# One row instead of a 128-row sum of later keys, and the value products of two heads side by side in the array

## The chip, the cores and the metric

The kernel runs on one core of a Trainium2 chip. The metric is device time in microseconds (us). A core has a matrix engine (TensorE, PE in the profile; its weight loads are PEld), a vector engine (VectorE, DVE), a scalar engine (ScalarE, ACT), a general engine (GpSimd, POOL) and a sync engine (SP) that here starts DMAs. Each engine works off its own list of instructions in order; semaphores make one engine wait for another. Matmuls write into PSUM, eight banks of 128 partitions by 512 numbers.

## The reference, cut to what matters

One layer with two branches over 1024 prompt frames and 8 x 16 sample frames. The branch that the change touches is stick-breaking attention, 8 heads of 64:

```
z = q . k / 8                               # scores, keys s before query t only
log_fail = log_sigmoid(-z)                  # = -softplus(z)
after = sum of log_fail over the keys between s and t
a = exp(log_sigmoid(z) + after)
o = sum over s of a * v
```

So the weight of a key needs a sum of softplus over all later keys of the query. The other branch (HGRN2, a gated recurrence), the sample frames, the gates, two output projections and the norms make up the rest.

## The kernel before, in words

All matrix products of the projections are split into a high and a low float32r part: `product` (L603) issues one third of a window of 384 tokens, 8 matmuls of 128x384; this is called a piece below. The layer is worked off for four pairs of heads (p = 0 to 3). For each pair there is a stretch B (prompt attention, with the projection windows of the recurrence spread between its steps) and a stretch A (recurrence and samples, with the next pair's windows). The change is in B.

B has 27 steps n = 0 to 26. `STEPS` lists 24 score tiles: two query blocks of 512 (wd = 0, 1), for each the key tiles of 128 keys from the last (j = 4 wd + 3) down to 0, and for each key tile both heads h. `tile_rank` q is the tile's place in its query block, 0 being the last keys. Tiles on the diagonal (q = 0 to 3) have 128, 256, 384 and 512 query columns, later ones 512 (`first_col`). In step n each engine does, in this order:

- PE: the two score products of tile n into bank `Z[n % 3]` (L685, L686); half of the step's pieces; the log weights of tile n-2, added into the same bank as its scores (L699): minus the triangular sum of its softplus in a high and a low part (SPH, SPL), and minus a matrix of ones times the sum over all later tiles of that head (SUM, or its parts SUH and SUL); the other pieces; the value product of tile n-3 (L739), a float32 product with `v_nat` for all 128 columns of both heads, head 0 into bank `OB`, head 1 into `XB`.
- ACT: exp and ln of the scores of tile n (L1116, L1118), exp of the log weights of tile n-2 (`Aw`, L1126), and what belongs to a projection window (for the forget gate three operations in a row).
- DVE: softplus of tile n (L1370, on the diagonal L1374 too), its high and low part (L1381, L1383), for q > 1 the high and low part of the sum (L1389, L1391); then scans, copies and the splitting of the next weights (L1244, L1246).
- POOL: the causal mask on `Aw` (L1678) and the sum SUM = SUM + softplus (L1670), 128 rows.

With three score banks the scores of tile n may be written when tile n-3 is done: PE waits in front of them for the weights of tile n-3 (semaphore s_a, printed as "weights"). The lists of before and after are written out by hand; no scheduler moves anything.

At the end of the kernel the outputs of three windows w are scaled and added to the residual: six of eight rows by DVE (L1614, L1619), two by POOL (L1724, L1726), when ACT has made the window's scale `yrs` (L1220).

## Time and profile before

| what | value |
|---|---|
| median of 3 runs | 1157.36 us (1157.12 to 1159.33) |
| profiled execution | 1159.81 us, its span 1158.0 us |
| busy share PE, PEld, DVE, ACT, POOL | 96, 90, 64, 40, 24% |
| chain that ended last, by engine | PE 88%, DVE 6%, ACT 2% |
| stretch B of pair 0 | 83.7 to 175.2 us |

The page gives for each engine its busy time; since matmuls overlap, the distance between the starts of two matmuls says what one costs in a stream, not its duration. The chain that ended last lies on PE for nearly nine tenths of the span.

### The profile page before, as it was taken

What the parts mean: (1) busy time and instruction counts of PE and PEld (TensorE: products, weight loads), DVE (VectorE), ACT (ScalarE), POOL (GpSimd) and SP (SyncE); (2) the same over time, 40 slices, a digit from 0 to 9 for tenths busy, and PEclk for the clock granted to TensorE, in tenths of its full rate; (3) what the DMA queues carried; (4) which work ended last, traced back from release to release, by engine and by line L of the source; (5) the groups of instructions that cost most, each with busy time, mean ns of one, the idle gap of its engine ahead of it and who ended that gap; (6) DMA issues with size and microseconds to landing.
All of it is one profiled execution on the core that took longest, in us unless ns stands there. A gap on an engine that the chain in (4) does not pass through costs nothing.

```text
span 1158.0 us, 17212 instructions
## 1 busy us (share of the span) xinstructions
PE 1109.8 (96%) x6486; PEld 1039.7 (90%) x6486; DVE 739.9 (64%) x1347; ACT 466.6 (40%) x923; POOL 278.6 (24%) x306
## 2 busy tenths in 40 slices
PE   3999999999999999999999999999999999999994
PEld 2899988999988999988999987999999999999993
DVE  7747986787986787986787995764332312352228
ACT  4345544155544155543146545346022232242221
POOL 2113422213422213422114422110211100121225
PEclk9999999999999999999999999999999999999997
DMA  6023021115021115021115021205111111111144
GB/s 241 19 71 117 19 91 55 39 46 164 19 92 55 40 39 171 20 91 55 39 40 171 19 91 55 101 19 179 56 37 37 54 39 37 43 49 37 38 182 163
DMA packets 41458, 84.89 MB, mean 73 GB/s; under 512 B 2080, under 2 KB 22176, under 8 KB 41248
## 3 DMA queue, kind: packets, MB, share of 16 engines
q1 hardware_dynamic: 40800, 81.43, 21.6%
q10 hardware_dynamic: 576, 2.36, 0.6%
q8 instruction: 52, 0.85, 0.3%
q14 instruction: 30, 0.25, 0.1%
HBM read 67.27 MB, written 16.52 MB: 72 GB/s over the span
## 4 chain that ended last, share of the span: by engine, by line
PE 88%; DVE 6%; ACT 2%; DMA 1%; issue 1%; SPq 0%; DVEq 0%; ACTq 0%
PE bank L623 56%; PE bank L909 9%; PE bank L699 5%; PE bank L739 5%; PE bank L832 2%; PE bank L855 2%; PE bank L686 2%; PE bank L685 2%; DVE xw L1344 1%; DVE imaskL L1303 1%; DVE yb L1614 1%; PE bank L873 1%; PE bank L783 1%; PE bank L761 1%; DVE St L1530 1%
## 5 line engine op out<-in xcount | busy, mean ns | idle before, releaser
L623 PE MATMUL bank<-xl,wh 128*128 128x384 f32 x1344 | 459.0, 342 | 6.7 <-DVE xl L1340 6.7
L623 PE MATMUL bank<-xh,wh 128*128 128x384 f32 x1344 | 454.9, 338 | 4.3 <-ACT xh L1090 3.5
L623 PE MATMUL bank<-xh,wl 128*128 128x384 f32 x1344 | 456.7, 340 | 0.0
L623 PEld LDWEIGHTS bank<-xl,wh 128*128 128x128 f32 x1344 | 253.5, 189 | 14.3 <-DVE xl L1340 8.1
L623 PEld LDWEIGHTS bank<-xh,wh 128*128 128x128 f32 x1344 | 253.8, 189 | 13.5 <-issue 10.6
L623 PEld LDWEIGHTS bank<-xh,wl 128*128 128x128 f32 x1344 | 253.9, 189 | 7.9 <-issue 4.2
L1244 DVE CAST wh<-wr 128x1024 fp32r<-128x1024 f32 x64 | 51.1, 798 | 102.3 <-PE bank L623 102.3
L1034 ACT ACTIVATE slot<-bank,ngate 128x384 f32<-128x384 f32 x48 | 27.7, 578 | 190.7 <-PE bank L623 188.0
L1701 POOL TENSOR_TENSOR imaskH<-i_nat,k 128x512 fp32r<-128x512 f32 (+1 forms) x36 | 50.5, 1407 | 188.1 <-PE bank L832 188.1
L1246 DVE TENSOR_TENSOR wl<-wr,wh 128x1024 fp32r<-128x1024 f32 x64 | 93.1, 1454 | 2.2
L1713 POOL TENSOR_TENSOR slot<-slot,slot 128x384 f32<-128x384 f32 x24 | 32.7, 1364 | 241.0 <-DVE slot L1579 240.8
L1116 ACT ACTIVATE E<-bank 128x512 f32<-128x512 f32 (+3 forms) x96 | 46.9, 489 | 96.6 <-PE bank L686 96.4
L739 PE MATMUL bank<-Aw,v_nat 128*128 128x512 f32 (+3 forms) x192 | 77.4, 484 | 0.0
L1578 DVE TENSOR_TENSOR slot<-bank,slot 128x384 f32<-128x384 f32 x24 | 13.4, 557 | 100.2 <-PE bank L909 100.2
L1670 POOL TENSOR_TENSOR SUM<-SUM,E 128x512 f32<-128x512 f32 (+3 forms) x64 | 60.2, 941 | 60.5 <-DVE SUL L1391 43.8
L1370 DVE SCALAR_TENSOR_TENSOR E<-E,bank 128x512 f32<-128x512 f32 (+3 forms) x96 | 52.6, 548 | 33.9 <-ACT E L1118 33.8
L909 PE MATMUL bank<-gl,wh 128*128 128x384 f32 x192 | 65.0, 339 | 0.0
L909 PE MATMUL bank<-gh,wh 128*128 128x384 f32 x192 | 65.0, 339 | 0.0
L909 PE MATMUL bank<-gh,wl 128*128 128x384 f32 x192 | 65.0, 339 | 0.0
L1126 ACT ACTIVATE Aw<-bank 128x512 f32<-128x512 f32 (+3 forms) x96 | 46.2, 481 | 42.3 <-PE bank L699 42.3
L1530 DVE SCALAR_TENSOR_TENSOR St<-St,gg,bank 128x128 f32<-128x128 f32 x128 | 44.3, 346 | 23.6 <-PE bank L855 15.8
L1303 DVE SCALAR_TENSOR_TENSOR imaskL<-i_nat,k,imaskH 128x128 fp32r<-128x128 f32 x160 | 53.5, 397 | 0.0
(193 smaller groups left out, 1749.1 us busy)
## 6 DMA issues: line engine op xcount, KB each, us to landing
wr<-wch SPq DMA_DIRECT2D x64, 512.0 KB, 3.7
KTc<-ckT SPq DMA_DIRECT2D x4, 2048.0 KB, 8.9
Vc<-cv SPq DMA_DIRECT2D x4, 2048.0 KB, 8.3
xw<-xT SPq DMA_DIRECT2D x6, 768.0 KB, 10.1
graw<-gated SPq DMA_DIRECT2D x8, 576.0 KB, 5.8
xres<-xT SPq DMA_DIRECT2D x1, 4608.0 KB, 16.6
yT<-yb SPq DMA_DIRECT2D x6, 576.0 KB, 3.0
okT<-kT ACTq DMA_DIRECT2D x4, 576.0 KB, 3.0
```

Of the source, the lines that this page charges most:

```text
L623: i = nc.tensor.matmul(CH[n % 2][:, 0:WIN], weights[:, k, :], rows[:, k, w * WIN:(w + 1) * WIN], start=(m == 0), stop=(m == 23))
L699: return nc.tensor.matmul(Z[m % 3][:, lo:QW], weights, rows[:, lo:QW], start=False, stop=True, skip_group_check=True)
L739: nc.tensor.matmul(OH[h][:, c0:QW], v_nat[:, j * P:(j + 1) * P], Aw[m % 2][:, c0:QW], start=(j == 4 * wd + 3), stop=(j == 0), skip_group_c ...
L909: i = nc.tensor.matmul(bk[:, 0:WIN], weights[:, t, :], rows[:, ROW_OF[t], w * WIN:(w + 1) * WIN], start=(m == 0), stop=(m == 11))
L1116: nc.scalar.activation(E[n % 3][:, c0:QW], Z[n % 3][:, c0:QW], ACT.Exp).then_inc(s_E, 1)
L1244: V.tensor_copy(wh[g % 2][:, :, :], wr[g % 3][:, :, :]).then_inc(s_whi, 1)
L1246: V.tensor_tensor(wl[g % 3][:, :, :], wr[g % 3][:, :, :], wh[g % 2][:, :, :].bitcast(F32), ALU.subtract).then_inc(s_wlo, 1)
L1303: i = V.scalar_tensor_tensor(imaskL[:, b0 + b, :], i_nat[:, c * P:(c + 1) * P], rows[:, b:b + 1], imaskH[:, b0 + b, :].bitcast(F32), ALU.m ...
L1370: i = V.scalar_tensor_tensor(e[:, c0:QW], e[:, c0:QW], 88.0, Z[n % 3][:, c0:QW], ALU.min, ALU.max)
L1530: V.scalar_tensor_tensor(St[(n + 1) % 8][:, :], St[n % 8][:, :], gg[:, n:n + 1], Z[b % 2][:, s * P:(s + 1) * P], ALU.mult, ALU.add).then_i ...
L1670: G.tensor_tensor(dst[:, lo:QW], dst[:, lo:QW], src[:, lo:QW], ALU.add).then_inc(s_S, 1)
L1701: G.tensor_tensor(imaskH[:, b0:b0 + blocks, :], i_nat[:, None, c * P:(c + 1) * P].broadcast_to([P, blocks, P]), rows[:, :, None].broadcast ...
```

## The change

1. SUM, SUH and SUL go, with POOL's additions. The sum of softplus over all later keys and the tile's own is the same for every key of an earlier tile, so one row is enough. It is taken from the finished log weights: row 0 of the tile's bank minus the raw score of row 0. ACT copies that score row to `zr` (one partition) between its exp and its ln; DVE, in `later_row`, subtracts (s_S, "later_row"), rounds to the high part and subtracts for the low part (s_Sl), which lie in rows 0 and 32 of a tile `RT`, zero elsewhere. DVE does this for tile n-2 in step n, behind that step's softplus and its parts. PE adds `rows_r` (ones in rows 0 and 32) times `RT` with one float32r product of at least 256 columns.
2. Row 0 of bank `Z[n % 3]` is read by DVE, so PE waits in front of the scores of tile n also for `later_row` of tile n-3.
3. The value products of both heads come together in the even steps, each with 64 columns of weights, into partitions 0 to 63 and 64 to 127 of the one bank OB. `Aw` has three buffers. The gating reads one bank with one DVE operation instead of two.
4. DVE also finishes the last two output rows of each window; POOL does so no more. In every pair DVE clears `RT` first.

```diff
+Y_ROWS = ((0, 3), (3, 6), (6, 8))
@@ TensorE, in step n
-                        c0 = min(c0, QW // 2)
+                        if n >= 3:
+                            need(pe, s_S, SUMS * p + sums_until(n - 3))
+                        c0 = row_col(n)
...
-                            cs = first_col(m - 2)
-                            if q == 1:
-                                add(negones, SUM[h], cs)
-                            else:
-                                add(negones_r[:, :], SUH[h], cs)
-                                add(negones_r[:, :], SUL[h], cs)
+                            pe.wait_ge(s_Sl, SUMS * p + sums_until(m - 2))
+                            add(rows_r[:, :], RT[h], row_col(m - 2))
...
-                        nc.tensor.matmul(OH[h][:, c0:QW], v_nat[:, j * P:(j + 1) * P], Aw[m % 2][:, c0:QW],
+                    if n >= 4 and n % 2 == 0:
+                        for h in range(2):
+                            r = slice(DH * h, DH * h + DH)
+                            nc.tensor.matmul(OB[r, c0:QW], v_nat[:, j * P + DH * h:j * P + DH * h + DH],
+                                             Aw[(n - 4 + h) % 3][:, c0:QW], start=(j == 4 * wd + 3), stop=(j == 0),
@@ ScalarE, in step n, between exp and ln
-                        need(act, s_S, SUMS * p + (sums_until(n - 3) if n >= 3 else 0))
+                        if STEPS[n][1] > 0:
+                            need(act, s_Sl, SUMS * p + (sums_until(n - 3) if n >= 3 else 0))
+                            nc.scalar.activation(zr[n % 3][0:1, row_col(n):QW], Z[n % 3][0:1, row_col(n):QW], ACT.Copy)
@@ VectorE
+            def later_row(p, m):
+                h, cols = STEPS[m][2], slice(row_col(m), QW)
+                row = zr[m % 3][0:1, cols]
+                dve.wait_ge(s_a, NS * p + m + 1)
+                V.tensor_tensor(row, Z[m % 3][0:1, cols], row, ALU.subtract).then_inc(s_S, 1)
+                V.tensor_copy(RT[h][0:1, cols], row).then_inc(s_Sh, 1)
+                V.tensor_tensor(RT[h][32:33, cols], row, RT[h][0:1, cols].bitcast(F32), ALU.subtract).then_inc(s_Sl, 1)
...
+                    if 2 <= n <= NS + 1 and STEPS[n - 2][1] > 0:
+                        later_row(p, n - 2)
...
-                for lo, hi in ((0, 3), (3, 6)):
+                for i, (lo, hi) in enumerate(Y_ROWS):
```

PE's list around the scores of tile 17 of pair 0 (bank4 is `Z[2]`; L623 and L620 are pieces), before:

```order
L623 MATMUL bank1<-xl_50,wh0_57 128x384
L739 MATMUL bank7<-Aw1_116,v_nat_68 128x384 [waits weights_masked,weights]
L685 MATMUL bank4<-QS1_88,KS1_86 128x512 [waits weights]
L686 MATMUL bank4<-QL1_81,KS1_86 128x512
L699 MATMUL bank2<-SPH1_106,negtri_r_96 128x512 [waits softplus_high]
L699 MATMUL bank2<-SUH1_112,negones_r_97 128x384 [waits later_sum_high]
L699 MATMUL bank2<-SUL1_114,negones_r_97 128x384 [waits later_sum_low]
L699 MATMUL bank2<-SPL1_108,negtri_r_96 128x512 [waits softplus_low]
```

and now:

```order
L620 MATMUL bank1<-xl_50,wh0_57 128x384
L728 MATMUL bank5<-Aw0_114,v_nat_68 64x384 [waits weights_masked,weights]
L728 MATMUL bank5<-Aw1_115,v_nat_68 64x384
L684 MATMUL bank4<-QS1_88,KS1_86 128x512 [waits later_row,weights]
L685 MATMUL bank4<-QL1_81,KS1_86 128x512
L698 MATMUL bank2<-SPH1_106,negtri_r_96 128x512 [waits softplus_high]
L698 MATMUL bank2<-RT1_110,rows_r_97 128x384 [waits later_row_low]
L698 MATMUL bank2<-SPL1_108,negtri_r_96 128x512 [waits softplus_low]
```

Two value products stand together, the sum takes one product instead of two, and the scores have a second wait. DVE's list in step 16 (softplus of tile 16 out of bank3, then the sum's parts, a scan and the weight split), before:

```order
L1370 SCALAR_TENSOR_TENSOR E1_103<-E1_103,bank3 128x512 [waits scores_log]
L1381 CAST SPH0_105<-E1_103 128x512 [waits log_weights,softplus]
L1383 TENSOR_TENSOR SPL0_107<-E1_103,SPH0_105 128x512 [waits softplus_high]
L1389 CAST SUH0_111<-SUM0_109 128x512 [waits later_sum]
L1391 TENSOR_TENSOR SUL0_113<-SUM0_109,SUH0_111 128x512 [waits later_sum_high]
L1423 SCALAR_TENSOR_TENSOR lf_74<-k2_89,lf_74 128x128 [waits forget_log]
L1244 CAST wh1_58<-wr1_53 128x1024 [waits window_product,chunk_loaded1]
L1246 TENSOR_TENSOR wl1_54<-wr1_53,wh1_58 128x1024 [waits weights_high]
```

and now, with the row of tile 14 (bank4):

```order
L1380 SCALAR_TENSOR_TENSOR E1_103<-E1_103,bank3 128x512 [waits scores_log]
L1391 CAST SPH0_105<-E1_103 128x512 [waits log_weights,softplus]
L1393 TENSOR_TENSOR SPL0_107<-E1_103,SPH0_105 128x512 [waits softplus_high]
L1295 TENSOR_TENSOR zr2_113<-bank4,zr2_113 1x512 [waits weights]
L1298 CAST RT0_109<-zr2_113 1x512 [waits later_rows_zeroed,later_row]
L1300 TENSOR_TENSOR RT0_109<-zr2_113,RT0_109 1x512 [waits later_row_high]
L1424 SCALAR_TENSOR_TENSOR lf_74<-k2_89,lf_74 128x128 [waits forget_log]
L1236 CAST wh1_58<-wr1_53 128x1024 [waits window_product,chunk_loaded1]
L1238 TENSOR_TENSOR wl1_54<-wr1_53,wh1_58 128x1024 [waits weights_high]
```

The subtraction that reads bank4 stands behind three operations that need the scores of tile 16.

## Rows read from the trace of the kernel before

**Rows 1.** Busy time by stretch: us, busy us (count) per engine, PEclk granted clock, DMA share, GB/s.
```profile
83.00:176.00 93.00, 93.00 (x494) 82.63 (x496) 73.97 (x148) 49.45 (x106) 30.95 (x50) 1.00 0.23 76
0.00:83.00 83.00, 62.63 (x308) 56.54 (x309) 56.63 (x69) 37.89 (x56) 15.51 (x12) 0.98 0.32 111
```

**Rows 2.** Timeline, PE in pair 0's stretch B: start, duration, engine, line, tiles, count.
```profile
83.67 0.28 PE L685 MATMUL bank<-QS,KS 128*128 128x256 f32 x1
...
151.61 1.02 PE L739 MATMUL bank<-Aw,v_nat 128*128 128x512 f32 x2
...
152.70 0.39 PE L686 MATMUL bank<-QL,KS 128*128 128x512 f32 x1
...
153.16 0.40 PE L699 MATMUL bank<-SUH,negones_r 128*128 128x512 f32 x1
...
153.40 0.40 PE L699 MATMUL bank<-SUL,negones_r 128*128 128x512 f32 x1
```

**Rows 3.** Timeline, PE at the sample scores behind stretch B, four column groups of 32.
```profile
175.17 0.61 PE L756 MATMUL bank<-kTs,qbd 128*128 128x128 f32 x4
175.71 1.92 PE L761 MATMUL bank<-KTc,qbd 128*32 128x512 f32 x16
177.56 0.44 PE L623 MATMUL bank<-xh,wh 128*128 128x384 f32 x1
177.84 0.34 PE L623 MATMUL bank<-xl,wh 128*128 128x384 f32 x1
178.01 0.34 PE L623 MATMUL bank<-xh,wl 128*128 128x384 f32 x1
```

**Rows 4.** Timeline, ACT and DVE on one 512-column tile of stretch B.
```profile
153.13 0.60 ACT L1116 ACTIVATE E<-bank 128x512 f32<-128x512 f32 x1 [1.73 <-PE bank L686]
...
153.76 0.63 ACT L1118 ACTIVATE E<-E 128x512 f32<-128x512 f32 x1
154.30 0.58 ACT L1126 ACTIVATE Aw<-bank 128x512 f32<-128x512 f32 x1
154.43 0.69 DVE L1370 SCALAR_TENSOR_TENSOR E<-E,bank 128x512 f32<-128x512 f32 x1 [0.36 <-ACT E L1118]
...
156.22 0.42 DVE L1389 CAST SUH<-SUM 128x512 fp32r<-128x512 f32 x1
```

**Rows 5.** Groups by form: operations on fewer partitions and on fewer columns, mean ns.
```profile
L1401 DVE TENSOR_TENSOR zA<-bank,zA 64x512 f32<-64x512 f32 x16 | 11.0, 689 | 21.3 <-PE bank L739 20.8
...
L1431 DVE COPY bm<-lf 128x8 f32<-128x8 f32 x4 | 0.7, 170 | 0.0
```

**Rows 6.** Timeline: PE starting again after a wait for DVE.
```profile
189.55 0.29 DVE L1295 SCALAR_TENSOR_TENSOR Es<-Es,k 128x128 f32<-128x128 f32 x1 [0.80 <-ACT Es L1155]
...
189.90 0.42 PEld L768 LDWEIGHTS bank<-k,Es 128*128 128x128 f32 x4 [1.47 <-DVE Es L1295]
```

**Rows 7.** Timeline, narrower tiles: ACT's exp and DVE's low part, 256 and 384 columns.
```profile
92.04 0.38 ACT L1116 ACTIVATE E<-bank 128x256 f32<-128x256 f32 x1 [0.86 <-PE bank L686]
...
94.08 0.43 DVE L1383 TENSOR_TENSOR SPL<-E,SPH 128x256 fp32r<-128x256 f32 x1
...
94.22 0.49 ACT L1116 ACTIVATE E<-bank 128x384 f32<-128x384 f32 x1
...
96.66 0.56 DVE L1383 TENSOR_TENSOR SPL<-E,SPH 128x384 fp32r<-128x384 f32 x1
```

**Rows 8.** Timeline: work that can stand ahead of a tile, on DVE and ACT.
```profile
109.30 1.23 DVE L1246 TENSOR_TENSOR wl<-wr,wh 128x1024 fp32r<-128x1024 f32 x1
...
111.53 0.61 ACT L1022 ACTIVATE kb<-kb,lbv 128x384 f32<-128x384 f32 x1
```

**Rows 9.** Timeline, the end of the kernel.
```profile
1128.28 2.87 DVE L1619 TENSOR_TENSOR yb<-yb,xres 128x1152 f32<-128x1152 f32 x1
...
1142.14 0.52 ACT L1220 ACTIVATE yrs<-yrs 128x384 f32<-128x384 f32 x1
...
1152.14 1.36 DVE L1619 TENSOR_TENSOR yb<-yb,xres 128x1152 f32<-128x1152 f32 x1
```

More of the change, by code:

```diff
@@ L180, in rows_until, with row_col @@
     return sum(tile_rank(i) > 0 for i in range(n + 1))
-def sum_rows_until(n):
-    return sum(tile_rank(i) > 1 for i in range(n + 1))
-SPLITS, SUM_SPLITS = rows_until(NS - 1), sum_rows_until(NS - 1)
+SPLITS = rows_until(NS - 1)
+def row_col(n):
+    return min(first_col(n), QW // 2)
 SW = PAST + P
@@ L271, in build @@
         negtri_r, _ = take("negtri_r", [P, P], F32R)
-        negones_r, _ = take("negones_r", [P, P], F32R)
+        rows_r, _ = take("rows_r", [P, P], F32R)
         bm, _ = take("bm", [P, NBLK + STREAMS])
@@ L281, in build @@
         SPL = [take(f"SPL{i}", [P, QW], F32R)[0] for i in range(2)]
-        SUM = [take(f"SUM{h}", [P, QW])[0] for h in range(2)]
-        SUH = [take(f"SUH{h}", [P, QW], F32R)[0] for h in range(2)]
-        SUL = [take(f"SUL{h}", [P, QW], F32R)[0] for h in range(2)]
-        aw_o = off[0]
-        Aw = [take(f"Aw{i}", [P, QW])[0] for i in range(2)]
+        RT = [take(f"RT{h}", [P, QW], F32R)[0] for h in range(2)]
+        zr = [take(f"zr{i}", [P, QW])[0] for i in range(3)]
+        aw_o = off[0] + 4 * QW
+        Aw = [take(f"Aw{i}", [P, QW])[0] for i in range(3)]
         hrs_s, _ = take("hrs_s", [P, P])
@@ L382, in build @@
         s_sp = sem("softplus")
-        s_S = sem("later_sum")
+        s_S = sem("later_row")
+        s_rz = sem("later_rows_zeroed")
         s_sph = sem("softplus_high")
         s_spl = sem("softplus_low")
-        s_Sh = sem("later_sum_high")
-        s_Sl = sem("later_sum_low")
+        s_Sh = sem("later_row_high")
+        s_Sl = sem("later_row_low")
         s_cr = sem("masks_rounded")
@@ L491, in attention_over @@
             need(eng, s_a, NS * (p + 1))
-            need(eng, s_S, SUMS * (p + 1))
+            need(eng, s_Sl, SUMS * (p + 1))
         def recurrence_over(eng, p, norm=True):
@@ L586, in _ @@
             for w in range(NW):
-                for lo, hi in ((0, 3), (3, 6), (6, 8)):
-                    if lo < 6:
-                        sp.wait_ge(s_yo, 2 * w + lo // 3 + 1)
-                    else:
-                        sp.wait_ge(s_yo3, w + 1)
+                for i, (lo, hi) in enumerate(Y_ROWS):
+                    sp.wait_ge(s_yo, 3 * w + i + 1)
                     r = slice(lo, hi)
@@ L702, in _ @@
                         if q == 0:
[L703 removed]
+                            pe.wait_ge(s_cr, 3)
                             pe.wait_ge(s_sp, t + 1)
@@ L1122, in _ @@
                         act.wait_ge(s_cum, t + 1)
-                        need(act, s_av, t - 1)
+                        need(act, s_av, t - 2)
                         if m < 2:
                             need(act, s_hg, 3 * p)
-                        nc.scalar.activation(Aw[m % 2][:, c0:QW], Z[m % 3][:, c0:QW], ACT.Exp).then_inc(s_a, 1)
+                        nc.scalar.activation(Aw[m % 3][:, c0:QW], Z[m % 3][:, c0:QW], ACT.Exp).then_inc(s_a, 1)
                     for c, w in late:
@@ L1332, in _ @@
             V.tensor_copy(negtri_r[:, :], negtri).then_inc(s_cr, 1)
-            V.tensor_copy(negones_r[:, :], negones).then_inc(s_cr, 1)
+            V.memset(rows_r[:, :].bitcast(F32), 0.0).then_inc(s_cr, 1)
+            dve.wait_ge(s_cr, 2)
+            for r in (0, 32):
+                i = V.memset(rows_r[r:r + 1, :].bitcast(F32), 1.0)
+            i.then_inc(s_cr, 1)
             dve.wait_ge(s_mt, 1)
@@ L1362, in _ @@
                 recurrence_over(dve, p - 1, norm=False)
+                for h in range(2):
+                    V.memset(RT[h][:, :].bitcast(F32), 0.0).then_inc(s_rz, 1)
                 late = []
@@ L1398, in _ @@
                             dve.wait_ge(s_av, NS * p + n - 2)
-                            for g in range(2):
-                                r = slice(DH * g, DH * g + DH)
-                                i = V.tensor_tensor(zA[r, wd * QW:(wd + 1) * QW], OH[g][r, :], zA[r, wd * QW:(wd + 1) * QW],
-                                                    ALU.mult)
-                            i.then_inc(s_gA, 1)
+                            z = zA[:, wd * QW:(wd + 1) * QW]
+                            V.tensor_tensor(z, OB[:, :], z, ALU.mult).then_inc(s_gA, 1)
                     if n == 12:
@@ L1730, in _ @@
                     add_square(k, w)
-            pool.wait_ge(s_xr, 16)
-            add_square(KT_N - 2, 0)
-            add_square(KT_N - 2, 1)
-            finish(0)
-            add_square(KT_N - 2, 2)
-            finish(1)
-            finish(2)
+            for w in range(NW):
+                add_square(KT_N - 2, w)
 def constants():
```

76 lines of the change are left out of this document (15 added, 61 removed).

## The prediction, written before the changed kernel ran

> **What bounds the kernel now.** I read the busy time by stretch first, then the timelines of PE, ACT and DVE in stretch B, then the groups by form, last the end of the kernel. In pair 0's stretch B, PE is busy for 93.00 of 93.00 us, at granted clock 1.00, its upper level of 2.4 GHz; DVE is busy for 74 us, ACT for 49, POOL for 31 [rows 1]. The stretch runs from the first scores at 83.67 to the sample scores at 175.17, 91.5 us [rows 2, 3], and there are four of them. PE never waits in it, so what PE loses or saves there counts in full, unless a new wait appears. The question is therefore whether the other engines still keep ahead of PE once it has two waits in front of each pair of scores.
>
> **PE work.** In a stream a 512-column float32r product costs 0.24 us (SUH at 153.16, SUL at 153.40 [rows 2]), a 384-column one 0.174 [rows 3], a 256-column one by the same rate 0.12. A piece is 8 x 0.174 = 1.39 us. A value product of 512 columns is float32, two records: from its start at 151.61 to the last scores at 152.70 are 1.09 us, of which the first scores take 0.24, so it costs 0.85 [rows 2].
>
> *Sum of later keys.* In a pair of heads 16 tiles have q > 1: 8 of 512 columns, 4 of 384 and 4 of 256, that now need one product instead of two: 8 x 0.24 + 4 x 0.174 + 4 x 0.12 = 3.1 us. The 4 tiles with q = 1 exchange a float32 product of 128 columns (0.21) for a float32r one of 256 (0.12): 0.4. Saved: 3.5 us a pair.
>
> *Value products.* The 24 of a pair have 9216 columns together, 9216 / 512 x 0.85 = 15.3 us. The nearest row for column groups are the sample scores: 16 records of 512 columns in four groups of 32. One after the other they would take 16 x 0.425 = 6.8 us; they took 1.85 (175.71 to 177.56), four rounds of 0.425 and 0.15 [rows 3]. So groups run side by side, both records of a product too. But there is a toll: 0.11 before (the four 128-column records ahead end at 175.17 + 0.425 = 175.60, the next start is 175.71), the 0.15, and 0.11 behind (0.28 to the next start where 0.17 is usual): 0.37 us for one excursion. With 12 excursions a pair the value products cost 15.3 / 2 + 12 x 0.37 = 12.1 us; saved 3.2. The bounds: no toll, 7.7; no overlap of the two heads, 15.3 + 4.4 = 19.7. I take 12.1, the row being of the same kind.
>
> The toll has a page: the Trainium skill, TensorEngine Tiling, "Key Properties", says that a change of the tiling mode, other than one of the tile, drains TensorE. The trace agrees, with the 0.37. A second page speaks against full overlap: the Trainium skill, TensorE: Matmul & The Clock Gate, Part 3, says that matmuls start and end strictly in program order; then the second record of head 0 and the first of head 1 alone could share time, three rounds instead of two. The sample scores, four rounds for 16 records, do not look like that.
>
> Together PE has 6.7 us less per stretch, 27 us in all. If nothing waited, that would be the result.
>
> **The new wait, step by step.** Now take the order of the lists. In step n, PE issues the scores of tile n; ACT does exp, the copy of a row, ln; DVE does the softplus of tile n, its high part, its low part, and only then the subtraction of `later_row` for tile n-2. PE's scores of tile n+1 wait for just this subtraction, since bank Z[(n+1) % 3] is that of tile n-2. So each step holds a closed loop: scores n, ACT, DVE, scores n+1. Before, the wait was for the weights of tile n-2 alone, which ACT makes without DVE's work of the same step. Behind the waiting scores on PE stand all of its pieces, log weights and value products, as the list is in order.
>
> Its length for 512 columns, off the diagonal: scores 2 x 0.24; from their end at 152.94 to ACT's start at 153.13, 0.2; from there to the end of DVE's low part, 153.13 to 156.22, 3.09 [rows 4]; the copy of the row, not in the trace, put at 0.41: two ACT operations in a row start 0.54 apart (153.76, 154.30) where exp and ln, which depends on it, are 0.63 apart, so with the copy between them it is about 1.04; the subtraction 0.69 with a PSUM operand, as the 128x512 softplus takes; 0.06 until PE starts (189.84 to 189.90 [rows 6]); 0.11 for a weight load that nothing hides, from the 0.28 in [rows 3]. Sum 0.48 + 0.20 + 3.09 + 0.41 + 0.69 + 0.06 + 0.11 = 5.0 us. One partition instead of 128 should save nothing, since 64x512 takes 689 ns as 128x512 does; the low end is the 170 ns of a 128x8 operation [rows 5], for which the loop would be 0.52 shorter on DVE and about 0.3 on ACT, 4.2. I take 5.0.
>
> PE's own work, with 512 columns: odd steps 0.48 scores + 1.39 + 0.72 log weights = 2.6; even steps with two pieces 0.48 + 2.78 + 0.72 + 1.22 value products = 5.2. Each step takes the longer of its work and its loop, with no averaging, because every step closes its own. That is where it goes: odd steps are stretched from 2.6 to 5.0.
>
> Narrower: 256 columns, 92.04 to 94.42 (DVE's next start, 0.34 after the low part's) is 2.4, plus scores and hand-overs 0.55, copy 0.3, subtraction and hand-over 0.48: 3.7. For 384, 94.22 to 97.13: 2.9 + 0.67 + 0.4 + 0.48 = 4.45 [rows 7].
>
> Sum for one stretch:
> - steps 2, 3, 10, 11 at 3.7: 14.8
> - steps 4, 5, 12, 13 at 4.45: 17.8
> - steps 6, 7 (512 on the diagonal, with a mask of 0.3, no copy as j is 0) at 4.8, steps 14, 15 (copy, the row of 384) at 5.2: 20.0
> - steps 16, 17, 19, 21 at 5.0: 20.1
> - steps by PE's work: 0 and 1 at 3.0; 8 and 9 at 3.3 and 2.3 (tiles 6 and 7 have j = 0 and no row, so no new wait); 18, 20, 22 at 5.2; 23 to 26 at 2.6, 4.7, 2.1, 2.6: 39.2
> - two things in the loop's way: behind step 16 the weight split, 0.7 + 1.2 us, with 1.4 of the row and the scan, where the next softplus is ready after 2.4: 0.9; in step 9 the three forget operations of 0.6 on ACT, ahead of the next exp: 0.9 [rows 8].
>
> 113.7 us against 91.5: 22.2 us a stretch, 89 us over four. PE then waits for some 29 us in each.
>
> **The rest.** Clearing RT and the `rows_r` set-up stand where DVE is ahead of PE: nothing, at worst 4 x 0.6. POOL's additions go (its work in B was 31 us): nothing by itself; some DVE operations beside it get shorter, which my durations hold for the most part. Gating with one DVE operation: hidden. Stretch A and the projections behind it are the same.
>
> The end: DVE's addition beside POOL's took 2.87 us, alone 1.36. Alone, DVE needs 4 x 1.36 + 2 x 0.95 = 7.3 us for a window. The last scale is there at 1142.66; with a microsecond of window 1 still ahead, the end is at 1151.0, before it was 1153.5 [rows 9]. I take -2.5; if DVE were two operations behind, 0.
>
> The profiled execution is 1159.8 us: 1159.8 + 88.8 - 2.5 = 1246. It lies 2.4 above the median of the runs, so I say 1243.
>
> **The rivals.**
> 1. *The wait is covered.* Slower becomes faster if the row's subtraction came ahead of PE's scores in every step: then PE's 27 us and the end's 2.5 are all saved, 1128. For it speaks that PE never waited before with DVE busy for 74 of 93 us; against it, that the loop is in the lists and needs 5.0 us where PE has 2.6 to offer. It decides at a loop shorter than 2.6 us. 6%; another 2% for something near no change.
> 2. *Operations on one partition are nearly free.* The loop is 4.2 for 512 columns, correspondingly less for the others: 7 to 8 us less a stretch, even steps and those at 18, 20, 22 unchanged: about 1210. 15%.
> 3. *The heads don't overlap.* The value products cost 7.6 us more per stretch, but in steps with a loop part of it vanishes in the wait. What stays is 0.85 in each of 18, 20, 22, 24, 26 and 1.3 in the earlier ones: 5.6 a stretch, 1265. By three rounds instead of two it would be half of that, 1254. 8% together.
> 4. *TensorE's clock falls in the gaps of 2.4 to 3 us.* The first 83 us have PE busy for 75% and a granted clock of 0.98 [rows 1], which speaks against it. At 1.2 GHz an even step of 5.2 would need 10, up to 50 us a stretch: over 1300. 3%.
>
> My forecast has 66%, its own range 1225 to 1260. For the whole, 1200 to 1266 holds the time 8 times in 10. Faster by over 0.2% has 6%, within 0.2% (about what a measurement of this kernel can tell from no change) 2%, slower 92%.
>
> **What would show it.** Right: PE busy in the stretch B falls from 100% to about 75%; the page has idle time before the scores' matmul (QS, KS), near 29 us a stretch, put down to DVE's `zr` subtraction; 512-column tiles start 5.0 us apart; the value products of both heads lie in one 0.85 us with the next matmul 0.28 behind; the B stretch is near 114 us; from the last scale to the end of DVE's last operation are 8.4 us instead of 10.8. Wrong: scores of neighbouring 512-column tiles under 4.5 us apart (rival 2, or 1 under 4), value products of a pair over 1.3 us (rival 3), a granted clock under 0.95 in B (rival 4).

## The result: 8.7% slower

The changed kernel took 1259.14 us (median of 4 runs, 1256.47 to 1259.51) against 1157.51 us (4 runs, 1157.12 to 1159.33) of the kernel before: a ratio of 1.087, 95% interval 1.0851 to 1.0889. Forecast were 1243 us and slower; the time lies in the range of 1200 to 1266, beyond the middle by 16 us.

The page of the changed kernel, its busy times, the granted clock and the chain that ended last:

```profile
PE 1119.6 (89%) x6406; PEld 1026.8 (82%) x6406; DVE 775.1 (62%) x1467; ACT 487.3 (39%) x1003; POOL 187.3 (15%) x180
...
PEclk7999899999889999989999899999999999999998
...
PE 72%; DVE 14%; ACT 7%; issue 6%; DMA 1%; SPq 0%; ACTq 0%; DVEq 0%
...
L684 PE MATMUL bank<-QS,KS 128*128 128x512 f32 (+2 forms) x96 | 42.1, 438 | 94.7 <-DVE zr L1295 94.7
L684 PEld LDWEIGHTS bank<-QS,KS 128*128 128x128 f32 x96 | 18.5, 192 | 128.1 <-issue 128.1
```

DVE has gone from 6% of the chain to 14%, and one group has idle time before it that it had not: the first scores' matmul, 94.7 us put down to DVE's subtraction in `later_row`, 24 us a stretch, and 128.1 us before its weight load, 32 a stretch. The load stands in the list behind the same wait, but its figure counts too much. At 178.52 the value products keep PE busy and nothing waits, and still the load has 0.81 us before it:

```profile
178.52 0.19 PEld L684 LDWEIGHTS bank<-QS,KS 128*128 128x128 f32 x1 [0.81 <-issue]
```

So the wait lies between 24 and 32 us a stretch.

Busy time by stretch, in the columns of [rows 1]: pair 0's stretch B, then five single steps of it, 7, 8, 16, 18 and 20.

```profile
83.00:200.60 117.60, 93.77 (x466) 77.77 (x464) 83.36 (x175) 53.83 (x125) 12.31 (x20) 0.94 0.18 59
110.30:115.10 4.80, 2.56 (x13) 2.15 (x14) 3.41 (x8) 1.61 (x3) 0.45 (x1) 1.00 0.02 8
115.10:119.90 4.80, 4.78 (x17) 3.77 (x17) 3.35 (x6) 1.90 (x5) 0.53 (x1) 0.64 0.00 0
149.60:156.00 6.40, 6.40 (x26) 5.27 (x26) 3.88 (x8) 2.57 (x5) 0.87 (x1) 0.74 0.00 0
161.70:168.40 6.70, 6.70 (x26) 5.25 (x26) 5.23 (x10) 2.56 (x5) 0.00 (x0) 0.75 0.00 0
173.40:178.50 5.10, 5.10 (x25) 3.83 (x25) 4.50 (x9) 2.57 (x5) 0.00 (x0) 1.00 0.32 103
```

Step 7 is the typical odd step: 2.56 us of PE's work in 4.8. Steps 8, 16 and 18 have a granted clock of 0.64 to 0.75, to which I come back. The stretch went from 91.5 us [rows 2, 3] to 117.0 (first scores 83.61, sample scores 200.62). The last group of sample scores came at 699.8 us before and comes at 805.3 now, 105.5 later: four stretches that are 26.4 longer on average. From there to the end of the span it is 452.0 us instead of 458.2, 6.2 shorter. Together 99.3, and the two profiled executions differ by 99.5 (1159.81 and 1259.27). So the whole difference is in these two places. Of the 6.2, 2.5 lie between the last scale and the end of DVE's last operation (8.3 us instead of 10.8) and 1.7 behind it (2.8 instead of 4.5): the last transfer now carries two rows (384 KB), where three and then two rows were still to go, since SP's list has the last two behind the three. The other 2.0 lie ahead of the last scale and stay unexplained.

One turn of the loop in the changed kernel, step 21 (timeline of PE, ACT and DVE, projection pieces left out):

```profile
178.52 0.50 PE L684 MATMUL bank<-QS,KS 128*128 128x512 f32 x1
...
178.85 0.40 PE L685 MATMUL bank<-QL,KS 128*128 128x512 f32 x1
...
179.29 0.60 ACT L1105 ACTIVATE E<-bank 128x512 f32<-128x512 f32 x1 [2.10 <-PE bank L685]
...
179.78 0.57 ACT L1108 ACTIVATE zr<-bank 1x512 f32<-1x512 f32 x1
180.26 0.61 ACT L1110 ACTIVATE E<-E 128x512 f32<-128x512 f32 x1
...
180.91 0.69 DVE L1380 SCALAR_TENSOR_TENSOR E<-E,bank 128x512 f32<-128x512 f32 x1 [1.11 <-ACT E L1110]
...
181.63 0.43 DVE L1391 CAST SPH<-E 128x512 fp32r<-128x512 f32 x1
182.09 0.69 DVE L1393 TENSOR_TENSOR SPL<-E,SPH 128x512 fp32r<-128x512 f32 x1
182.70 0.67 DVE L1295 TENSOR_TENSOR zr<-bank,zr 1x512 f32<-1x512 f32 x1
...
183.52 0.47 PE L684 MATMUL bank<-QS,KS 128*128 128x512 f32 x1 [1.82 <-DVE zr L1295]
```

It closes in 5.00 us, the figure of the forecast. The row on one partition takes ACT 0.57 and DVE 0.67 us, where 128 partitions take 0.60 and 0.69. PE stands still for 1.82 us: it has nothing to do with the softplus of this tile yet, but the subtraction that frees its bank stands behind it, and behind its high and low part, in DVE's list.

### The profile page after: what moved, and what is told of

Its sections match the earlier page's. It is cut to its first block, busy times and chain, and to the rows that moved or that the text cites. A ratio compares the mean times of both kernels' runs of the same rounds, so it can differ in the third digit from the quotient of the medians.

```text
span 1257.3 us, 17168 instructions
## 1 busy us (share of the span) xinstructions
PE 1119.6 (89%) x6406; PEld 1026.8 (82%) x6406; DVE 775.1 (62%) x1467; ACT 487.3 (39%) x1003; POOL 187.3 (15%) x180
## 4 chain that ended last, share of the span: by engine, by line
PE 72%; DVE 14%; ACT 7%; issue 6%; DMA 1%; SPq 0%; ACTq 0%; DVEq 0%
PE bank L620 46%; PE bank L899 8%; PE bank L698 3%; PE bank L684 3%; DVE E L1380 2%; DVE zr L1295 2%; ACT E L1110 2%; PE bank L728 2%; PE bank L822 2%; DVE SPH L1391 2%; PE bank L845 2%; ACT E L1105 2%; PE bank L685 1%; DVE E L1384 1%; DVE imaskL L1307 1%
## 5 line engine op out<-in xcount | busy, mean ns | idle before, releaser
L620 PE MATMUL bank<-xl,wh 128*128 128x384 f32 x1344 | 464.4, 346 | 6.7 <-DVE xl L1348 6.7
L620 PE MATMUL bank<-xh,wh 128*128 128x384 f32 x1344 | 462.9, 344 | 4.2 <-ACT xh L1080 3.9
L620 PE MATMUL bank<-xh,wl 128*128 128x384 f32 x1344 | 465.0, 346 | 0.0
L620 PEld LDWEIGHTS bank<-xl,wh 128*128 128x128 f32 x1344 | 261.0, 194 | 12.8 <-DVE xl L1348 8.0
L620 PEld LDWEIGHTS bank<-xh,wh 128*128 128x128 f32 x1344 | 259.7, 193 | 13.0 <-issue 9.7
L620 PEld LDWEIGHTS bank<-xh,wl 128*128 128x128 f32 x1344 | 260.4, 194 | 6.3 <-issue 2.3
L684 PE MATMUL bank<-QS,KS 128*128 128x512 f32 (+2 forms) x96 | 42.1, 438 | 94.7 <-DVE zr L1295 94.7
L684 PEld LDWEIGHTS bank<-QS,KS 128*128 128x128 f32 x96 | 18.5, 192 | 128.1 <-issue 128.1
L1236 DVE CAST wh<-wr 128x1024 fp32r<-128x1024 f32 x64 | 43.5, 679 | 102.5 <-PE bank L620 100.1
L1659 POOL TENSOR_TENSOR Aw<-Aw,k 128x128 f32<-128x128 f32 x64 | 35.0, 547 | 254.6 <-ACT Aw L1118 254.6
```

The costliest lines, as they stand in the source:

```text
L620: i = nc.tensor.matmul(CH[n % 2][:, 0:WIN], weights[:, k, :], rows[:, k, w * WIN:(w + 1) * WIN], start=(m == 0), stop=(m == 23))
L684: nc.tensor.matmul(Z[n % 3][:, c0:QW], KS[h][:, keys], QS[h][:, queries], start=True, stop=False)
L1236: V.tensor_copy(wh[g % 2][:, :, :], wr[g % 3][:, :, :]).then_inc(s_whi, 1)
L1659: G.tensor_tensor(Aw[m % 3][:, c0:c0 + P], Aw[m % 3][:, c0:c0 + P], causal, ALU.mult).then_inc(s_am, 1)
```

## The experiments

Eleven kernels, each timed beside the kernel before on the same chip. "After" below is the changed kernel, 1.087.

| kernel | median, us | ratio to before, 95% | stretch B, us |
|---|---|---|---|
| after | 1259.1 | 1.087 [1.0851, 1.0889] | 117.0 |
| 1 row first | 1178.2 | 1.0165 [1.0149, 1.018] | 97.6 |
| 2 four banks | 1178.1 | 1.0162 [1.0145, 1.018] | 97.7 |
| 3 full value products | 1262.0 | 1.0889 [1.0869, 1.0908] | 120.0 |
| 4 end alone | 1155.0 | 0.9964 [0.9951, 0.9978] | 91.5 |
| 5 rows on GpSimd | 1152.5 | 0.9947 [0.9929, 0.9965] | 91.0 |
| 6 copy late | 1235.1 | 1.0663 [1.0644, 1.0681] | 111.1 |
| 7 kept busy, all steps | 1273.9 | 1.0996 [1.098, 1.1012] | 120.0 |
| 8 halves and end on before | 1140.7 | 0.9845 [0.9831, 0.986] | 88.5 |
| 9 kept busy, even steps | 1237.9 | 1.0676 [1.0659, 1.0692] | 112.2 |
| 10 rows spread | 1164.5 | 1.0041 [1.0028, 1.0055] | 93.7 |
| 11 rounding on ACT | 1196.6 | 1.0323 [1.0299, 1.0347] | 101.2 |

### Is it the loop? Kernels 1, 2 and 6

Kernel 1 puts the row ahead of the softplus in DVE's list:

```diff
                 for n in range(B_STEPS):
+                    if 2 <= n <= NS + 1 and STEPS[n - 2][1] > 0:
+                        later_row(p, n - 2)
                     if n < NS:
...
-                    if 2 <= n <= NS + 1 and STEPS[n - 2][1] > 0:
-                        later_row(p, n - 2)
```

> The changed kernel with one thing moved: in its step n DVE does the row of tile n-2 ahead of the softplus of tile n instead of behind it. Theory (a loop through DVE's softplus stretches each step to 5.0 us): the wait in front of the scores then ends with ACT's weights and one subtraction; for 512 columns scores 0.48 + 0.2 + exp, copy, ln 1.6 + weights 0.6 + subtraction 0.69 + 0.17 = 3.7 us in odd steps, 4.3 (covered by 5.2 of PE work) in even ones, and DVE's own work of about 4.0 us a step becomes the next limit. Stretch B falls from 117 to about 91 us, the time to about 1155. Rival (the time goes into the column halves and their tolls, or into a lower clock for some other reason): it stays within 10 us of 1259.

One change of order gives back 81 of the 102 us: 1178.2, stretch B 97.6. The direction is the theory's; the size was missed, 91 us and about 1155 were expected. PE still waits in it, for the row (34 us over the kernel) and for ACT's weights. A part of the 81 us is not the loop's but the clock's, as kernel 9 below shows: in this stretch it was granted at 0.98, where the changed kernel had 0.94.

Kernel 2 gives the scores a fourth bank, so that the row that frees one is a step older, and puts ACT's copy of the row behind the weights' exponential:

```diff
+        ZB = (bank[2], bank[3], bank[4], bank[7])
...
-                        if n >= 3:
-                            need(pe, s_S, SUMS * p + sums_until(n - 3))
+                        if n >= 4:
+                            need(pe, s_S, SUMS * p + sums_until(n - 4))
```

> The changed kernel with a fourth score bank (the one that the value products of head 1 used before), so that the scores of tile n wait for tile n-4, and with ACT's copy of the score row behind the weights of tile n-2 instead of between exp and ln. Theory of the loop: it now spans two steps, 2.3 us a step, and no longer binds; PE's work (about 85 us a stretch) or DVE's (about 4 us a step) does. Stretch B 85 to 89 us, time 1128 to 1145, faster than the kernel before. The granted clock in B goes back to 1.00. Rival (tolls or clock are the cost): above 1200.

A miss: 1178.1, stretch B 97.7 and not 85 to 89. The wait at the scores is nearly gone (12.8 us over the kernel, where it was 94.7), and another has come. In the second half DVE's list is full (25.73 of 30 us busy; from 142 to 177 us no operation of it waits for another engine), the granted clock is 0.94 and not 1.00, and PE waits further down, for the low part of a row (waits between two matmuls of the log weights at the end of the stretch):

```profile
150.00:180.00 30.00, 26.67 (x123) 20.53 (x121) 25.73 (x49) 13.88 (x29) 2.03 (x2) 0.94 0.26 88
```

```profile
174.06 0.50 PE L704 MATMUL bank<-RT,rows_r 128*128 128x512 f32 x1 [2.61 <-DVE RT L1309]
```

The change itself had loaded DVE: 83.4 us a stretch where it was 74.0 [rows 1]. POOL's additions of the sums left an idle engine behind and three row operations came to a busy one, at the price of whole tiles.

Kernel 6 has three banks as in the changed kernel, and only ACT's copy moved, behind the second exponential:

```diff
-                            nc.scalar.activation(zr[n % 3][0:1, row_col(n):QW], Z[n % 3][0:1, row_col(n):QW], ACT.Copy)
                         act.wait_ge(s_E, t + 1)
                         nc.scalar.activation(E[n % 3]..., ACT.Ln, bias=1.0).then_inc(s_L, 1)
...
                         nc.scalar.activation(Aw[m % 3]..., ACT.Exp).then_inc(s_a, 1)
+                    if n < NS and STEPS[n][1] > 0:
+                        act.wait_ge(s_sp, NS * p + n + 1)
...
+                        nc.scalar.activation(zr[n % 3]..., Z[n % 3]..., ACT.Copy).then_inc(s_zc, 1)
```

> The changed kernel with one thing moved: ScalarE copies the score row after the second exponential of the step, not between the first exponential and the logarithm. Theory (the closed loop scores, exponential, copy, logarithm, softplus, high, low, subtraction sets the step): the loop loses the copy's step to the logarithm of 0.41 to 0.57 us in the 21 steps with a row, so a stretch loses 8 to 11 us less what the copy costs in its new place, the kernel is at 1215 to 1240. If the loop doesn't set the step: 1257, unchanged. If the late copy delays the next exponential or the subtraction: 1250 to 1270.

1235.1 us, within the range, and no engine has less to do; the copy, which now also waits for the tile's softplus (`s_sp`), is out of the loop. But stretch B, 111.1 us, is only 5.9 shorter and not 8 to 11. The loop alone is seen where both kernels have the full clock, in step 19 of kernel 6:

```profile
161.77 0.50 PE L685 MATMUL bank<-QS,KS 128*128 128x512 f32 x1
...
166.45 0.47 PE L685 MATMUL bank<-QS,KS 128*128 128x512 f32 x1 [1.50 <-DVE zr L1299]
```

4.68 us instead of 5.00. The 0.32 is what the copy had put between the exponential and the logarithm (their starts were 0.97 apart with it, 179.29 to 180.26, and 0.63 without it [rows 4]), not the 0.57 that it lasts: the loop passes the change on to PE one for one. Against kernel 9 below, where the clock is 1.00 throughout, the loop's part is 0.1 to 0.3 us in a step that the loop bounds, 3 us in the stretch. The rest of the 5.9 is the clock's, granted at 0.98 for 0.94: steps 14, 16 and 18, slow in the changed kernel and not here, are 4.1 us shorter together, of which the loop explains 0.7.

### Do the value products gain? Kernels 3 and 8

Kernel 3 is the changed kernel with both value products over all 128 columns of the array, in a bank each, at the same place:

```diff
-                            nc.tensor.matmul(OB[r, c0:QW], v_nat[:, j * P + DH * h:j * P + DH * h + DH],
+                            nc.tensor.matmul((OB, XB)[h][:, c0:QW], v_nat[:, j * P:(j + 1) * P],
```

> The changed kernel, but the two value products of an even step have all 128 columns of weights each and go into two banks one after the other, as before the change. If the halves run side by side (a pair of 512 columns in 1.10 us with its toll against 1.70): 0.6 us more in each of the even steps that PE's work bounds, 18 to 26, and a few tenths in others, 3 to 5 us a stretch, so 1271 to 1279. If they don't overlap, or the toll eats the gain: 1259 or less.

Pair 0's stretch B is 3.0 us longer, as expected, but the kernel only 2 to 3 us and not 12 to 20. Pair 1 shows why: the rows are the stretch from its first to its sample scores, in the changed kernel and then in kernel 3.

```profile
283.76:403.50 119.74, 96.26 (x464) 80.26 (x462) 85.13 (x179) 55.03 (x129) 13.58 (x20) 0.91 0.21 68
```

```profile
286.00:407.00 121.00, 97.53 (x488) 82.71 (x487) 88.88 (x184) 57.89 (x135) 14.44 (x21) 0.97 0.23 72
```

The granted clock was higher, 0.97 for 0.91 (over the whole kernel 0.975 to 0.983 in its four runs, 0.964 to 0.972 in those of the changed kernel), and the stretch (286.83 to 404.96, 118.1 us) shorter than the changed kernel's 119.8. PE had more to do there; that this is why the clock was higher is likely, but not shown. So this comparison mixes two things. Kernel 8 does not: it is the kernel before, its sums on all partitions and its banks untouched, with the end of kernel 4 and the paired halves placed at the even steps ahead of the log weights:

```diff
+                    if n >= 4 and n % 2 == 0:
...
+                        for h in range(2):
+                            r = slice(DH * h, DH * h + DH)
+                            nc.tensor.matmul(OB[r, c0:QW], v_nat[:, j * P + DH * h:j * P + DH * h + DH],
+                                             Aw[h][:, c0:QW], start=(j == 4 * wd + 3), stop=(j == 0),
+                                             skip_group_check=True).then_inc(s_av, 1)
...
-                        nc.tensor.matmul(OH[h][:, c0:QW], v_nat[:, j * P:(j + 1) * P], Aw[m % 2][:, c0:QW],
```

> The kernel before (sums over all 128 partitions, no subtraction from the bank) with the finished rows at the end on VectorE and the value products of both heads issued together in the column halves into one bank, at the step of the second of them, ahead of the cumulative products. Theory (the value products gain in themselves; the loss is the row's wait): TensorE, which has no long waits there, loses 2.5 to 3.2 us of work per stretch, so 1155.0 of the version with the end alone, less 10 to 13: 1142 to 1146. If the two halves don't overlap or the switch of the tiling costs what they gain: 1155 to 1160. If pairing makes ScalarE wait for its buffer: over 1160.

1140.7 us, 1.55% faster than before and the fastest version here. Stretch B is 88.5 us with PE at work throughout, as these rows of it show:

```profile
83.40:172.00 88.60, 88.30 (x484) 75.14 (x483) 75.23 (x147) 47.75 (x102) 31.70 (x49) 1.00 0.24 79
```

In the trace the last sample scores come 12.8 us earlier than before (687.0 for 699.8), and from there to the end it is 6.1 less (452.1 for 458.2): together the 18.9 by which the spans differ, 1139.1 for 1158.0. The stretches so give 3.2 us each. Half of the change was good, and the other half hid it.

### The end. Kernel 4

The kernel before, with DVE finishing all eight rows of a window and POOL's `finish` gone, as in the changed kernel:

```diff
-                for lo, hi in ((0, 3), (3, 6), (6, 8)):
-                    if lo < 6:
-                        sp.wait_ge(s_yo, 2 * w + lo // 3 + 1)
-                    else:
-                        sp.wait_ge(s_yo3, w + 1)
+                for i, (lo, hi) in enumerate(Y_ROWS):
+                    sp.wait_ge(s_yo, 3 * w + i + 1)
```

> The kernel before with the last part of the change alone: DVE finishes all eight output rows, POOL none. Theory: DVE's operations take 1.36 us instead of up to 2.9 beside POOL, the end comes 2.4 us earlier: 1155.0, a ratio of 0.998. Rival: no change, since DVE has a third more to do.

1155.0 us, 0.36% faster: 4.2 us by the ratio (2.5 to 5.7 by its interval), where 2.5 was forecast. In its trace 2.5 lie between the last scale and the end of DVE's last operation, as worked out, and 1.6 in the transfer behind it, which the forecast left out. The sixth DVE operation of the last window follows the first in the changed kernel like this:

```profile
1247.20 1.35 DVE L1615 TENSOR_TENSOR yb<-yb,yrs 128x1152 f32<-128x1152 f32 x1
1248.58 1.36 DVE L1620 TENSOR_TENSOR yb<-yb,xres 128x1152 f32<-128x1152 f32 x1
...
1253.50 0.96 DVE L1620 TENSOR_TENSOR yb<-yb,xres 128x768 f32<-128x768 f32 x1
```

1.36 us each, where the addition beside POOL's had taken 2.87 [rows 9], and 7.3 us for a window, as worked out.

### What does the clock cost? Kernels 7 and 9

Steps 8, 14, 16 and 18 of the changed kernel are 0.8 to 1.5 us longer than PE's work or the loop explains. Step 16 begins like this (PE, behind a gap):

```profile
149.60 0.77 PE L684 MATMUL bank<-QS,KS 128*128 128x512 f32 x1 [2.59 <-DVE zr L1295]
150.16 0.63 PE L685 MATMUL bank<-QL,KS 128*128 128x512 f32 x1
150.59 0.52 PE L620 MATMUL bank<-xl,wh 128*128 128x384 f32 x1
150.91 0.52 PE L620 MATMUL bank<-xh,wl 128*128 128x384 f32 x1
...
153.04 0.39 PE L698 MATMUL bank<-SPH,negtri_r 128*128 128x512 f32 x1
153.27 0.34 PE L698 MATMUL bank<-RT,rows_r 128*128 128x384 f32 x1
```

The projections' matmuls start 0.32 us apart, where 0.174 is the distance at the upper level [rows 3]: PE runs at about the lower one, 1.2 GHz, for 3 us, and then the distances are the usual ones again. The granted clock of that step is 0.74. Kernels 7 and 9 fill the gap with work that nothing reads, products of a constant by a constant. Kernel 7 does it in every step from 8 on:

```diff
+                        if n >= 8:
+                            for _ in range(2 if n < 14 else 8):
+                                nc.tensor.matmul(XB[:, :], rows_r[:, :], rows_r[:, None, :].broadcast_to([P, 4, P]),
+                                                 start=True, stop=True)
                         need(pe, s_a, t - 2)
```

> The changed kernel with idle work for TensorE: ahead of the scores of steps 8 to 13 two, and of steps 14 to 23 eight products of a constant by a constant, 512 columns each, into a bank that nothing reads; they fit into the gap of 2.3 to 2.6 us in which TensorE waits for the row. Theory (part of the miss is the clock: steps 16 and 18 took 6.4 and 6.7 us at a granted clock of 0.75 where the others of their size took 5.0 to 5.2): with TensorE kept busy the granted clock of the stretch stays at 0.98 to 1.00, those steps come down to 5.0 to 5.3, a stretch loses 2 to 5 us and the kernel 8 to 20: 1237 to 1250, faster with more work. Rival (the long steps come from waits, the clock only follows): 1257 to 1275, the added work costs time or nothing.

1273.9 us, slower, in what was put down as the rival's range; but the rows say something else. The filler stands also in front of the odd steps' scores, where PE has no gap:

```profile
157.02 2.09 PE L684 MATMUL bank<-rows_r 128*128 128x512 f32 x8
159.30 0.47 PE L692 MATMUL bank<-QS,KS 128*128 128x512 f32 x1 [0.19 <-DVE zr L1303]
...
164.44 2.11 PE L684 MATMUL bank<-rows_r 128*128 128x512 f32 x8
166.39 0.39 PE L692 MATMUL bank<-QS,KS 128*128 128x512 f32 x1
```

The step from 154.30 to 159.30 is 5.0 us, filler included; the one from 159.30 to 166.39 is 7.1, its 5.1 of real work and 1.95 of filler in a row. So the test was built wrong. Kernel 9 puts it only in front of the even steps' scores, where the gaps lie (the lines are against kernel 7):

```diff
-                        if n >= 8:
-                            for _ in range(2 if n < 14 else 8):
+                        if n == 8 or n >= 14 and n % 2 == 0:
+                            for _ in range(8):
```

> The changed kernel with idle work for TensorE as in the run with fillers, but only where the long gaps lie: eight products of a constant by a constant, 512 columns each (about 1.95 us by that run's rows), ahead of the scores of step 8 and of steps 14, 16, 18, 20 and 22; none in the steps whose own work already fills them, where the earlier fillers added their whole length (steps of 7.1 us). Theory (the long steps 8, 14, 16 and 18 of the changed kernel come from the lower clock after the gap): they take 3.6, 5.2, 5.2 and 5.2 us instead of 4.8, 6.0, 6.4 and 6.7, a stretch loses 4 to 5 us, the kernel 14 to 20: 1237 to 1245. Rival (the clock follows the waits and costs nothing of its own): 1255 to 1265.

1237.9 us: more work, 21 us less time. The stretch takes 112.2 us (82.04 to 194.22), 4.8 less. Steps 8 and 16 of kernel 9 by stretch, and the starts of steps 18 and 19 from its timeline:

```profile
113.60:116.80 3.20, 3.20 (x17) 2.27 (x17) 2.46 (x6) 1.82 (x5) 1.00 (x1) 1.00 0.02 5
145.80:151.00 5.20, 4.95 (x26) 3.87 (x26) 3.95 (x8) 2.57 (x5) 0.46 (x1) 1.00 0.02 3
```

```profile
156.82 0.47 PE L692 MATMUL bank<-QS,KS 128*128 128x512 f32 x1 [0.95 <-DVE zr L1303]
161.96 0.50 PE L692 MATMUL bank<-QS,KS 128*128 128x512 f32 x1
```

Step 8 is 3.2 us for 4.8, step 16 5.2 for 6.4, both at granted clock 1.00, and step 18, between the two scores, 5.14 for 6.7. The clock was a cost of its own.

### Can the one-row sum be saved? Kernels 5, 10 and 11

All three are the four-bank kernel with DVE relieved. Kernel 5 leaves only the subtraction on DVE; POOL rounds the row and takes its low part:

```diff
-                V.tensor_copy(RT[h][0:1, cols], row).then_inc(s_Sh, 1)
...
-                V.tensor_tensor(RT[h][32:33, cols], row, RT[h][0:1, cols].bitcast(F32), ALU.subtract).then_inc(s_Sl, 1)
+                        G.tensor_copy(RT[h][0:1, cols], row).then_inc(s_Sh, 1)
+                        G.tensor_tensor(RT[h][32:33, cols], row, RT[h][0:1, cols].bitcast(F32), ALU.subtract).then_inc(s_Sl, 1)
```

> The four-bank kernel (the row's copy behind the second exponential) with the rounding of the row and its low part moved from VectorE to GpSimd; only the subtraction from the score bank stays on VectorE. Theory (VectorE's one-row operations took the place of the loop as the limit there, 82.9 of 98 us busy and no gap from step 14 on): VectorE loses 0.41 + 0.68 us per tile, some 20 us of a stretch, and falls to about 62; GpSimd's two operations (some 0.6 to 1.4 us each) have two steps of slack; TensorE's own 78 us decide, the stretch takes 84 to 89 us, the kernel 1122 to 1145. Rival (the wait chain itself, not VectorE's load, holds the four-bank kernel): the stretch stays at 96 to 98 us and the kernel at 1170 to 1180. Second rival (GpSimd working beside VectorE slows VectorE): in between or slower, with longer VectorE operations in the rows.

1152.5 us, a half per cent faster than before: DVE's list was the limit of kernel 2. But stretch B is 91.0 us, not 84 to 89, and DVE is not down at 62 us:

```profile
83.40:175.00 91.60, 87.72 (x467) 71.95 (x465) 75.62 (x135) 55.27 (x125) 46.20 (x60) 1.00 0.23 76
```

Its 128x512 casts grew while POOL was at work; the groups by form between 100 and 170 us, kernel 5 and then kernel 11, in which POOL has no row:

```profile
L1395 DVE CAST SPH<-E 128x512 fp32r<-128x512 f32 x12 | 9.7, 811 | 0.4
```

```profile
L1402 DVE CAST SPH<-E 128x512 fp32r<-128x512 f32 x11 | 5.0, 452 | 0.4
```

Kernel 10 removes what looked like the last wait, ACT's copy waiting for a row buffer (12.6 us a stretch in kernel 5), with one copied row at each of partitions 0, 32, 64 and 96 of a tensor:

```diff
-                        need(act, s_Sl, SUMS * p + (sums_until(n - 3) if n >= 3 else 0))
-                        nc.scalar.activation(zr[n % 3][0:1, row_col(n):QW], ...
+                        need(act, s_S, SUMS * p + (sums_until(n - 4) if n >= 4 else 0))
+                        nc.scalar.activation(zc[32 * (n % 4):32 * (n % 4) + 1, row_col(n):QW], ...
```

> The four-bank kernel with GpSimd's row operations and, besides, the copied score rows in four buffers in place of three (one row each at partitions 0, 32, 64 and 96 of one tensor, the difference in one of two further rows). Theory (what is left of the waits there is ScalarE's copy waiting for a buffer, 12.6 us of waiting for GpSimd's low row per stretch, up to 3.0 each, and what follows from it): the copy no longer waits, TensorE's gaps shrink, the stretch falls from 91.0 to 86 to 89 us, the kernel from 1152.5 to 1132 to 1145. Rival (GpSimd's 1.9 us per tile on the way from the subtraction to the product, and VectorE's casts that take 1.0 us beside it, hold it): 1148 to 1156, no better than with three buffers.

The wait for POOL went, and the kernel got slower, 1164.5 us, outside both expectations. ACT's copy now waits 19.9 us of the stretch for DVE's softplus, where it was 10.0. And the cast of every second step starts right behind POOL's subtraction (timeline):

```profile
157.74 1.28 POOL L1677 TENSOR_TENSOR RT<-zr,RT 1x512 fp32r<-1x512 f32 x1
...
157.87 1.44 DVE L1397 CAST SPH<-E 128x512 fp32r<-128x512 f32 x1
```

1.44 us for an operation of 0.43: it starts 0.13 behind POOL's and ends 0.29 after it, at 159.31. By the Trainium skill, SBUF — State Buffer, "Who interferes with whom", a VectorE cast in a two-port mode and GpSimd share one pair of ports, and who comes second is blocked until the first is done. The trace agrees, with the two ends beside each other; that this cast runs in such a mode is not shown. It does not tell kernel 10 from kernel 5 (842 ns on average for 811); what else holds this kernel was not tested.

Kernel 11 takes POOL out: ACT rounds the row of tile n-3 in step n, and DVE takes its low part behind the next subtraction.

```diff
+                        nc.scalar.activation(RT[h][0:1, cols], zr[h][0:1, cols], ACT.Copy).then_inc(s_Sh, 1)
...
+                        V.tensor_tensor(RT[h][32:33, cols], zr[h][0:1, cols], RT[h][0:1, cols].bitcast(F32),
+                                        ALU.subtract).then_inc(s_Sl, 1)
```

> The four-bank kernel with spread rows, GpSimd's two row operations taken away again: ScalarE rounds the difference of tile n-3 in step n, after the logarithm, and VectorE takes its low part after the subtraction of tile n-2. Theory (GpSimd beside VectorE lengthened VectorE's 128x512 casts from 0.43 us in the changed kernel to 0.84, up to 1.44, and that held the version with GpSimd): those casts are back at 0.43 us; VectorE keeps about 75 us of work per stretch, 8 less than the four-bank kernel with all row operations, and the stretch of 94.6 us falls to 87 to 91: 1137 to 1152. Rival (the longer way ScalarE, VectorE, ScalarE, VectorE for one row holds it): 94 to 98 us per stretch, 1164 to 1180.

The casts are back at 452 ns, as expected, so POOL's row operations were what lengthened them; but the time is 1196.6 us, worse than the rival's figure. One row now passes DVE, ACT and DVE again, a step later, and PE waits for it at the log weights (all waits of this kind in pair 0's stretch, total, times, longest):

```profile
PEld bank L705 <- DVE RT L1412: 16.7, 18, 2.7
...
PE bank L705 <- DVE RT L1412: 10.9, 9, 2.4
```

None of the three reaches kernel 8, which leaves the sums as they were.

## Why the prediction was right, and by how much it was off

*The loop, the largest term: right.* 512 columns 5.00 us (steps 19 and 21) for 5.0; 384 columns 4.3 for 4.45; 256 columns 3.5 for 3.7; odd steps stretched to it, and the fillers of kernel 9 vanish in them. Kernels 1 and 6 show it by cutting it. The share of each is smaller than their gains, since the clock has its part in both: 5.00 against 4.68 us in step 19 is the clean figure. One partition is as dear as 128 (rival 2 is out: the operations take 0.57 and 0.67 us; of the copy's 0.57 the loop feels 0.34, for which 0.41 was put in). PE was busy for 80% of the stretch, with 24 to 32 us of idle time in front of the scores, for the 75% and 29 us named as signs.

*Value products: right, the toll too.* The last piece ahead of a pair, and the pair itself, in the changed kernel; then the last piece ahead of a single product in the kernel before, whose own row is in [rows 2]:

```profile
177.24 0.34 PE L620 MATMUL bank<-xl,wh 128*128 128x384 f32 x1
177.51 1.08 PE L728 MATMUL bank<-Aw,v_nat 128*64 128x512 f32 x4
```

```profile
151.44 0.34 PE L623 MATMUL bank<-xl,wh 128*128 128x384 f32 x1
```

The pair starts 0.10 us later than the 0.17 at which the single product follows its piece. From its start to the next scores at 178.52 are 1.01 us, 0.16 more than the 0.85 of one product, and the scores' own distance is 0.33 where 0.24 is usual. That is 1.20 for the 1.22 of the forecast, a toll of 0.35 for 0.37, and kernel 8's 3.2 us a stretch is the saving worked out. So two float32 products of 512 columns in the two halves take the time of one and a toll. Rival 3 is out, in its form of three rounds too: three rounds of 0.425 are 1.27 from start to start, without any toll.

*The end: the term right, one left out.* DVE's part is 2.5 us as forecast. The transfer behind it, 1.7 us shorter, was not in the sum, nor were the 2.0 ahead of the last scale.

*The clock: the step that failed.* It was taken as 1.00, and its fall, rival 4, was given 3% and priced at whole even steps at half speed, over 1300 us. The row that spoke against it, a stretch at 0.98 with PE busy for 75%, was an average over 83 us and not a gap of this length [rows 1]. Its sign, a granted clock under 0.95 in B, did come: 0.94 in pair 0 and 0.91 in pair 1. What the runs show is a smaller thing than the price put on it: after gaps of 1.94 to 2.59 us some steps run partly at the lower level and come back to the upper one within the step, 0.8 to 1.5 us a step. Kernel 9 prices it at 21 us of the kernel, 4.8 in pair 0's stretch. Against the sum of 1246 for a profiled execution, kernel 9's 1237.0 is 9 lower: its four stretches together are 82.4 us longer than before for 88.8, and behind the last sample scores it saves 5.3 for 2.5. So two errors of opposite sign stand in the 1259, 22 us up for the clock (between the profiled executions) and 9 down for the rest, and it was luck that the time fell within the forecast's own range of 1225 to 1260.

*The rest.* The stretch's sum of 113.7 became 117.0 in pair 0: the four slow steps +5.2, the narrow tiles -0.9, and -0.8 for the forget operations, of which step 9 (2.37 us for 3.2) shows nothing. They delay the exponential of tile 10 instead (to 123.21): step 10 takes 3.95 us where the other three of its width take 3.5, so they cost 0.4 for 0.9. The rest cancels. In pair 1, at clock 0.91, it was 119.8. Rival 1 needed a loop under 2.6 us, which even the four-bank kernels did not offer in the end, since DVE's own list was full; that DVE's added 9 us a stretch would be the next limit, the prediction did not say.

## What to carry to other kernels

Before freeing a buffer by an engine's last operation of a step, write down the loop that this closes (from the buffer's writer round to itself) and compare it with the writer's shortest step, not with the mean: a loop of 5.0 us against steps of 2.6 and 5.2 cost 26 us a stretch, 5 of them by the clock that fell behind its gaps, although no engine had more than 83 of 117 us of work beside PE. Operations on one row are priced like whole tiles, so moving a sum from a tile to a row saves only what it takes off the engine that bounds the kernel, and costs a whole tile's time wherever the row is made. And part a change with two ideas in it: one of them alone was worth 1.5%.
